# Where the norms' gain vectors are multiplied in ahead of the Q, K and V projections

### What does this kernel compute?

```python
def rms_norm(x, g):
    xf = x.astype(F32)
    y = xf * lax.rsqrt(jnp.mean(xf * xf, axis=-1, keepdims=True) + RMS_EPS)
    return (y * g.astype(F32)).astype(x.dtype)

hk = rms_norm(x, p['norm_kv'])
k = (hk @ p['w_k'])                      # 1024 x 1024
v = (hk @ p['w_v'])                      # 1024 x 1024
h = rms_norm(x, p['norm_mix'][1])
q = (h @ p['w_q'][0])                    # 1024 x 1024
```

### What does the change do?

Q, K and V use `high` and `low` without a gain: one instruction of 128x1024 on each engine for each chunk in place of eight of 128x128. The gain goes to the activations. `norm_high` and `norm_low` are gone here; in their place eight instructions over 128x520 on ACT (`gained_high`) and eight on DVE (`gained_low`) make the parts of the activations times the Q gain, in new places (`qh`, `ql`), and eight more on each make those times the K/V gain in the old places, two after each of chunks 1 to 4. `gained_high` waits until all copies to `hT` are done; `product` 0 and 8 wait for the low part of each block of 128 rows as they come to it. `high` and `low` of chunks 0 and 1 now stand ahead of the norm: on ACT between the expert stage and `norm_a(2)`, on DVE between its last work of the expert stage and the wait for POOL's gathers.

```diff
+        qh = take(U_parts, 0, (DC, T))
+        ql = take(V_parts, 0, (DC, T))
 # ACT
             moe_a(0)
+            high(KVQC, KVQ0, 0)
+            high(KVQC + 1, KVQ0, 1)
             norm_a(2, lambda e, t: e.wait_ge(moe_comb, t + 1))
-            norm_high(2, 18, kvqh)
-            high(KVQC, KVQ0, 0, gain=1)
+            def gained_high(q):
+                to, gain = ((qh, 1), (kvqh, 4))[q // DC]
+                s.activation(to[:, q % DC, :], hT[:, q % DC, :], ACT.Copy, scale=gains[:, gain, q % DC:q % DC + 1])\
+                    .then_inc(kv_hi, 1)
+            s.wait_ge(norm_ev, 27)
+            for q in range(DC):
+                gained_high(q)
...
-                if n + 1 < 3 * DC:
-                    high(KVQC + n + 1, kvq_block((n + 1) // 2), (n + 1) % 2, gain=1 if n + 1 < DC else 4)
+                if 2 <= n + 1 < 3 * DC:
+                    high(KVQC + n + 1, kvq_block((n + 1) // 2), (n + 1) % 2)
+                if 1 <= n < 5:
+                    gained_high(DC + 2 * n - 2)
+                    gained_high(DC + 2 * n - 1)
 # PE
                 for c in range(DC):
+                    if ready is not None:
+                        ready(c)
...
-            pe.wait_ge(norm_lo, 10)
-                product(KVQC + n, n % 2, low_parts(kvq_block(n // 2), n % 2), of(kvqh), of(hT_parts))
+                x_h, x_l = (qh, ql) if n < DC else (kvqh, hT_parts)
+                product(KVQC + n, n % 2, low_parts(kvq_block(n // 2), n % 2), of(x_h), of(x_l),
+                        ready=(lambda c: pe.wait_ge(kv_lo, n + c + 1)) if n % DC == 0 and n <= DC else None)
 # DVE
+                if layer == 0:
+                    low(KVQC, KVQ0, 0)
+                    low(KVQC + 1, KVQ0, 1)
                 for t in range(5):
                     r = rows_of(t)
                     e.wait_ge(gathered[t], 32 * (layer + 1))
...
-            norm_low(5, kvqh)
-            low(KVQC, KVQ0, 0, gain=1)
+            def gained_low(q):
+                of_h, to, gain = ((qh, ql, 1), (kvqh, hT_parts, 4))[q // DC]
+                e.wait_ge(kv_hi, q + 1)
+                e.scalar_tensor_tensor(to[:, q % DC, :], hT[:, q % DC, :], gains[:, gain, q % DC:q % DC + 1],
+                                       plain(of_h[:, q % DC, :]), ALU.mult, ALU.subtract).then_inc(kv_lo, 1)
+            for q in range(DC):
+                gained_low(q)
...
-                if m + 1 < 3 * DC:
-                    low(KVQC + m + 1, kvq_block((m + 1) // 2), (m + 1) % 2, gain=1 if m + 1 < DC else 4)
+                if 2 <= m + 1 < 3 * DC:
+                    low(KVQC + m + 1, kvq_block((m + 1) // 2), (m + 1) % 2)
+                if 1 <= m < 5:
+                    gained_low(DC + 2 * m - 2)
+                    gained_low(DC + 2 * m - 1)
```

More of the change, by code:

```diff
@@ L380, in build @@
         ld_past = sem("ld_past")
+        kv_hi, kv_lo = sem("kv_hi"), sem("kv_lo")
         rows_out = sem("rows_out")
@@ L988, in _, with product @@
         def _(pe):
-            def product(chunk, pair, w, rhs_h, rhs_l, i=0, first=True, last=True):
+            def product(chunk, pair, w, rhs_h, rhs_l, i=0, first=True, last=True, ready=None):
                 pe.wait_ge(split_lo, i * 12 + (chunk + 1))
                 for c in range(DC):
+                    if ready is not None:
+                        ready(c)
                     for half in range(2):
```

### What does the profiler show before the change?

One profiled execution on the slowest core, in us unless ns is written; L12 is line 12 of the kernel. 1 busy time (PEld: TensorE's weight loads), 2 busy tenths in 40 slices (PEclk: granted clock), 3 DMA queues, 4 the chain that ended last, 5 costly groups with the idle time before them and its releaser, 6 DMA issues. The chain is left out here.

```text
span 1573.3 us, 22571 instructions
## 1 busy us (share of the span) xinstructions
PE 1257.1 (80%) x8931; PEld 1097.9 (70%) x8931; DVE 605.7 (38%) x1165; ACT 438.7 (28%) x1018; POOL 161.9 (10%) x129
## 2 busy tenths in 40 slices
PE   2799999987999837888842998947997963888890
PEld 1799999986999737777732998835335963777770
DVE  2322133349322331111116369879665332111115
ACT  4323244442212400000006443327444240000001
POOL 0300000004000020000011035551000002000002
PEclk9899999999999758999985999968998955999995
DMA  8562322221222126888881256561452204788855
GB/s 242 213 256 87 100 81 81 83 91 56 82 81 81 54 109 224 321 319 323 320 269 68 81 173 217 203 247 54 161 183 85 81 0 179 297 322 321 323 218 200
DMA packets 113408, 270.88 MB, mean 172 GB/s; under 512 B 11094, under 2 KB 69742, under 8 KB 105134
## 3 DMA queue, kind: packets, MB, share of 16 engines
q1 hardware_dynamic: 92768, 230.77, 41.3%
q0 software_dynamic: 9424, 33.13, 5.6%
q10 hardware_dynamic: 11142, 5.96, 1.4%
HBM read 225.43 MB, written 44.40 MB: 172 GB/s over the span
## 5 line engine op out<-in xcount | busy, mean ns | idle before, releaser
L999 PE MATMUL ps<-hT_parts,wh 128*128 128x260 f32 x1280 | 367.6, 287 | 0.0
L1145 PE MATMUL ps<-U,ring 128*128 128x128 f32 x2048 | 240.9, 279 | 44.4 <-DVE U L1604 44.4
L1145 PEld LDWEIGHTS ps<-U,ring 128*128 128x128 f32 x2048 | 235.1, 195 | 52.1 <-issue 33.5
L999 PEld LDWEIGHTS ps<-hT_parts,wh 128*128 128x128 f32 x1280 | 247.1, 193 | 0.0
L997 PE MATMUL ps<-x_parts,wh 128*128 128x260 f32 x768 | 220.1, 287 | 8.7 <-ACTq L764 7.9
L998 PE MATMUL ps<-x_parts,ring_parts 128*128 128x260 f32 x768 | 217.8, 284 | 0.0
L1366 DVE TENSOR_TENSOR ring_parts<-ring,wh 128x1024 fp32r<-128x1024 f32 x80 | 97.9, 1224 | 249.4 <-ACT wh L725 249.4
L997 PE MATMUL ps<-V_parts,wh 128*128 128x260 f32 x512 | 148.4, 290 | 7.3 <-DVE U_parts L1482 4.3
L997 PEld LDWEIGHTS ps<-x_parts,wh 128*128 128x128 f32 x768 | 145.9, 190 | 9.1 <-ACTq L764 8.0
L998 PE MATMUL ps<-V_parts,ring_parts 128*128 128x260 f32 x512 | 147.0, 287 | 0.0
L998 PEld LDWEIGHTS ps<-x_parts,ring_parts 128*128 128x128 f32 x768 | 145.7, 190 | 0.0
(11 more groups left out here) (249 smaller groups left out, 1761.1 us busy)
## 6 DMA issues: line engine op xcount, KB each, us to landing
ring<-in_w_e_gate SPq DMA_DIRECT2D x32, 1024.0 KB, 4.9
ring<-in_w_e_up SPq DMA_DIRECT2D x32, 1024.0 KB, 7.7
ring<-in_w_e_down SPq DMA_DIRECT2D x32, 1024.0 KB, 8.6
ring<-in_w_uv SPq DMA_DIRECT2D x24, 1024.0 KB, 5.5
U<-slots_dram SPq DMA_DIRECT2D x32, 512.0 KB, 5.6
slots_dram<-U SPq DMA_DIRECT2D x32, 512.0 KB, 9.0
ring<-in_cache_k SPq DMA_DIRECT2D x32, 512.0 KB, 4.4
ring<-in_cache_v SPq DMA_DIRECT2D x32, 512.0 KB, 5.1
```

Source lines behind the costliest of these rows:

```text
L999: ins = pe.matmul(to, wh[:, chunk % 2, c, :], rhs_l(c, half), start=False, stop=last and c == DC - 1)
L1145: ins = pe.matmul(ps[:, 2 + q, f * SLOTS:(f + 1) * SLOTS], w[:, c, (f % 2) * P:(f % 2 + 1) * P], xsT[:, q, c, :], start=c == 0, stop=c == ...
```

### How long did it take before?

| | us |
|---|---|
| median of 3 runs | 1575.65 |
| lowest and highest | 1574.03, 1577.42 |
| span of the profiled execution (first to last instruction) | 1573.3 |
| the profiled execution's own time | not given; the span lies 2.35 below the median |
| PE busy in the span | 1257.1 (80%) |
| DVE busy | 605.7 (38%) |
| ACT busy | 438.7 (28%) |
| POOL busy | 161.9 (10%) |
| mean granted TensorE clock | 0.901 of full speed |

### Did it help?

The kernel now needs 1.8% less time.

| us | before | changed |
|---|---|---|
| median of the runs of this comparison (4 and 4) | 1574.89 | 1546.33 |
| lowest and highest | 1574.03, 1577.42 | 1543.83, 1549.41 |
| span of the profiled execution | 1573.3 | 1542.9 (its own time 1544.70) |
| DVE busy | 605.7 | 567.9 |
| ACT busy | 438.7 | 412.2 |

The ratio is 0.9818, 95% interval 0.9801 to 0.9835: faster by 28.6 us, between 26 and 31. Forecast were 1546.8 us and a gain of 28.8.

What follows compares the result with a forecast made beforehand. PE bound chunks 0 to 9; before the first product and in chunks 10 to 23 PE waited for DVE's `low`. Gains 6.2 + 0.6 + 22 = 28.8 us gave median 1546.8; range 1543 to 1553, stretched to 1561.

Steps and rivals of the forecast that it cites:

- The contended part: Chunks 10 to 23: one whole `low` goes between POOL's two products, so PE's waits vanish; gain 22 us, range 18 to 23.
- Rival A: Chunks 10 to 23: POOL's second product goes ahead of DVE's waiting `low`; only 13 us gained, 1562.5 us; chance 0.1.
- the 22.6 us of excess: Chunks 10 to 23 took 110.8 us against 88.2 at 6.3 us each; put down to 14.3 of waits and the clock.
- POOL's delay: POOL's second product comes 1.1 us later behind `low`; costed at nothing, or counted in full, a sum of 21 us.
- The gap: Before the first product: early splits and block-wise activations start PE at 854.8, not 861.0; gain 6.2 us, bounds 5.5 to 6.3.
- The clock: Product 0: PE at work before the granted clock falls, so it runs faster; gain 0.6 us, bounds 0 to 2.4.
- Chunks 0 to 9: PE is the bound and stays it despite added blocks on DVE and ACT; nothing gained, nothing lost.
- Loads: Weight loads move with the chunks; w_v for chunk 16 is hidden by 0.4 us, DMA share rises to about 0.76.
- B: Rival: gain in the gap alone, since DMA loads replace `low` as the last; 1555 to 1568 us; chance 0.08.
- C: Rival: POOL, held off by each `low`, lags and w_v loads hold up PE; 13 us slower, 1588 us; chance 0.03.
- D: Rival: the change does not do what it says, the first product starting no sooner, for instance; 1553 us; chance 0.02.

Runs made afterwards that it cites:

- its repetition: The changed kernel run again, unedited, beside two kernels with unread transposes on one chip: 1544.60 us, 0.9822 of the kernel before.
- one constant: `EARLY` 28 in place of 24, four more page products beside the projections: changed kernel 1536.34 us (0.9770), kernel before 1569.56 us (0.9984).

### Why was the prediction right?

**The contended part, 22 us: 22.5.** This was the largest term and its mechanism is shown from both sides: cut `low` into eight pieces with nothing else changed, and 19.6 of the 22.5 us come back; take POOL's reading away from the kernel before, and the 22.5 us go without the change. The choice on which the term stood was who goes next when DVE and POOL both wait. It was read from one row, DVE's first instruction ending just behind POOL's first product, and it held for the instruction of 1.22 us: it ended at C + 6.2, as worked out, in each period with two sums (2.57 to 2.59 us from its start). Rival A, DVE last, is out. A whole `low` is ready 0.6 us ahead of need by the sum, and PE never waited for it; with two pieces it did.

The prediction's account of the 22.6 us of excess does not add up: 14.3 us of waits and 6.6 of clock are 20.9. PE was busy 96.5 us in this stage before and 88.3 now, so 8.2 us are not waits. With `low` in two, at a clock of 1.00, PE's busy time is still 1.8 us above 88.3; what that part is no run shows. The reading "2.17 for eight when POOL is off" is inexact too: at 931.02 POOL's product began 0.2 us after DVE's chain and took 4.21 us, so it was POOL that waited.

**POOL's delay.** POOL's second product did come 1.0 us later, and it did not matter, as the sum had it. The product behind DVE took 3.41 us in place of 2.44, and counting the delay in full, 21 us in all, would have been wrong: with two buffers the product has until the next period's second sum. By the Trainium skill's rule of the exclusive lock, page "SBUF — State Buffer", section "SBUF: two separate sides", that product has to wait for DVE's whole instruction; the trace agrees. In the periods with one sum POOL is even held up less than before: 3.25 us for its product, where the chain of eight made it 4.21.

**The gap, 6.2 us: 6.0.** PE started 1.69 us after the last copy; 1.5 was worked out. The 0.2 are mostly in the instructions, which carry a gain and were priced by lines that do not: `gained_high` takes 0.72 us where line 804 had 0.62, `gained_low` 0.75 where line 1482 had 0.68. The three hand-overs are 0.22 us together. The cover for the early splits was there: 14.68 us of idle time behind them on DVE.

**The clock, 0.6 us: -0.3.** The sign was wrong, and the value lies outside the bounds, 0 and 2.4. The step that failed: "With a start at 854.8 PE is at work before that fall". The fall came earlier in this execution, before the first product and not during it. Granted clock in the changed kernel (third number from the right, before DMA share and GB/s; PE alone):

```profile
851.00:852.00 1.00, 0.11 (x2) 1.00 0.00 0
852.00:853.00 1.00, 0.55 (x8) 0.95 0.00 0
853.00:854.00 1.00, 0.00 (x0) 0.50 0.00 0
```

It had fallen by 853.0, before PE's start at 854.51, and came back at about 859.7, so product 0 took 8.4 us in place of 8.1. The bounds should have reached below zero: the time of the fall was read as if it belonged to the program, and it moves from run to run. Counted from R it fell after 13.6 us in the kernel before, after 11.7 in the changed kernel, 12.2 in its repetition and 12.6 in the kernel with `high` in eight, whose part up to product 0 is the same. In the last the clock was back 2.8 us after the first product's start (855.0 and 852.27) and product 0 took 7.3 us; in the changed kernel it was back after 5.1 us. That the two shortfalls of the sum, 0.2 us in the gap and 0.9 in the clock, were half made up by 0.5 more in the contended part is luck, if a small one.

**Chunks 0 to 9: 0.** 52.51 us against 52.52, with the extra blocks on DVE and ACT inside.

**Loads.** The forecast was that w_v for chunk 16 lands at C14 + 2.1 and is hidden. ACT waited for it once, 1.6 us, until 949.14, and C14 is 946.94: C14 + 2.2. PE did not wait. The DMA share is 0.77; 0.76 was worked out. Rivals B and C had no part, and D is out by the start of the first product. Rival A's time, 1562.5 us, lay just outside the 1561 us to which the range was stretched for it.

**The sum.** 28.8 us were forecast, 28.2 lie in the two stages by the traces and 28.6 between the medians; the last agrees more closely than its interval of 26 to 31 can show.

### What carries over to other kernels?

Where DVE's two-input instructions share SBUF with POOL's, the number of DVE's instructions per hand-over counts more than their length. A chain of two or eight that has to wait for POOL lets POOL's next product in behind its first instruction; one large one has nothing left to wait. So a per-block factor is better put on whichever operand lets the other be processed whole. A gain on a critical path that splits into two covered halves shows fully only when both are done, and after such a change it is worth asking what can be moved into the stage in which the helpers now have room: here one constant gave 8 us more, where in the kernel before it gave 4 by the two stages of the trace and 2.3 between the medians.

### What did the runs show of the hardware?

- The clock does not follow the sum of PE's waits: in the stage from C9 to C23 it stayed at 1.00 with `low` in two (11.6 us of waits in eight) and had a mean of 0.94 with `low` in eight (11.3 us in six).
- POOL and DVE do not simply alternate. With both waiting at POOL's end DVE's instruction went first; but when DVE's chain was under way first, POOL waited for all eight. In the run with `low` in eight and one page sum the chain began at 924.20 and took 1.69 us, as in the earlier chunks with POOL idle (1.71), and POOL's product, started 0.22 us behind it, took 3.74 us in place of 2.40.
- DVE's two-input instruction is not disturbed by a POOL memset of 128x1024 (0.95 us) at all: 2.17 us for eight beside it, 2.19 where POOL is idle.
- Fourteen unread transposes between 852.9 and 854.7 (1.75 us) and twelve before kept the granted clock at 1.0 where it had fallen to 0.5; they delayed the last copy to `hT` by 0.04 us.
- The stage from C23 to the end, the same instructions in all kernels with 24 pages, took 534.8 to 542.8 us in the profiled executions. A difference of 3 us in one profiled span says nothing of a change in another stage.
